# The last FFN with seven half products: the order of the side work on four engines, and one input pair moved

## What was changed

The weight sums of pair q + 1 are made at the start of pair q (before: those of q + 2, spread over pair q). GpSimd's lo parts of weights stand between the lo parts of z and not behind all of them. ScalarE's copies, gates and roundings are reordered. In the list of pairs the first input pair of the next part stands in front of a part's output pairs. Among the ordinary tiles, VectorE and ScalarE make z sooner between the parts of ht, and TensorE waits for each bank where it needs it. z is made as soon as the readers of its own buffer are done.

```diff
 PAIRS = [x for p, n in enumerate(PARTS)
-         for x in ([("in", p, c) for c in range(0 if p else STD_TILES // 2, n)]
+         for x in ([("in", p, c) for c in range(1 if p else STD_TILES // 2, n)]
+                   + [("in", p + 1, 0)] * (p + 1 < len(PARTS))
                    + [("out", p, m) for m in range(0, DC, 2)])]
...
             kind, p, n = PAIRS[q]
             if kind == "in":
-                return chunk_of(p, n) - 1 if n else None
-            return None if n else chunk_of(p + 1, 0) - 1
+                return chunk_of(p, n) - 1
+            return None if n or p < len(PARTS) - 1 else chunk_of(p + 1, 0) - 1
...
@@ gpsimd: chunk_lo_and_sums(c) is split into second_sums(c) and second_lo(c, 0..2)
-            half_lo_parts(0)
+            half_lo_parts(0, *LO_BY_POOL)
             chunk_lo_and_t1(2)
             for q, (kind, p, n) in enumerate(PAIRS):
                 c = chunk_made_before(q)
-                if c is not None and c % 2:
-                    chunk_lo_and_sums(c)
-                if q + 1 < len(PAIRS):
-                    half_lo_parts(q + 1)
-                if c is not None and c % 2 == 0:
+                if c is None:
+                    half_lo_parts(q + 1, *LO_BY_POOL)
+                elif c % 2 == 0:
                     chunk_lo_and_t1(c)
+                    half_lo_parts(q + 1, *LO_BY_POOL)
+                else:
+                    second_sums(c)
+                    if kind == "in":
+                        half_lo_parts(q + 1, LEFT_A11, LEFT_S3)
+                        second_lo(c, 0)
+                        half_lo_parts(q + 1, LEFT_A12)
+                        second_lo(c, 1)
+                        second_lo(c, 2)
+                        half_lo_parts(q + 1, LEFT_A22)
+                    else:
+                        for i in range(3):
+                            second_lo(c, i)
+                        half_lo_parts(q + 1, *LO_BY_POOL)
...
@@ scalar, an input pair
-                    if odd:
+                    if c is not None:
                         chunk_hi(c)
                     if kind == "in":
                         copy_half(q, LEFT_A11, 0, p1, 2)
-                        half_hi(q + 1, 0)
+                        half_hi(q + 1, 0, 1)
                         if odd:
                             sums_hi(c, 0)
-                        half_hi(q + 1, 1)
+                        copy_half(q, LEFT_S1, 3, p5, 1)
+                        half_hi(q + 1, 2)
                         if odd:
                             sums_hi(c, 1)
-                        elif c is not None:
-                            chunk_hi(c)
-                        copy_half(q, LEFT_S1, 3, p5, 1)
-                        half_hi(q + 1, 2, 3)
-                        copy_a21(q + 2)
+                        half_hi(q + 1, 3)
                         copy_half(q, LEFT_S2, 0, u2, 5)
-                        half_hi(q + 1, 4)
...
                         act.activation(gate_back, c22, ACT.Silu).then_inc(gated, 1)
+                        half_hi(q + 1, 4, 5)
...
                         act.activation(gate_front, c21, ACT.Silu).then_inc(gated, 1)
-                        half_hi(q + 1, 5, 6)
+                        copy_a21(q + 2)
+                        half_hi(q + 1, 6)
...
@@ vector
+                def z_free(c):
+                    done = 4 * (c // 2)
+                    if c % 2:
+                        v.wait_ge(ft_lo_done, done - 1)
+                    else:
+                        v.wait_ge(t_sum, done)
+                        v.wait_ge(ft_lo_done, done - 3)
...
                 ht_part(0)
+                std_up(0)
                 ht_part(1)
-                std_up(0)
+                std_up(1)
                 ht_part(2)
-                std_up(1)
                 ht_part(3)
...
@@ vector, an input pair
+                        left_sum(q + 1, 0, 1, 2, 3)
                         half(LEFT_S1)
...
                         v.tensor_tensor(c11, bank[1][:, 0:H], p1, ALU.add).then_inc(combined, 1)
-                        left_sum(q + 2, 0, 1)
                         half(LEFT_S2)
...
                         v.tensor_tensor(c22, bank[0][:, 0:H], t7, ALU.add).then_inc(combined, 1)
                         half_lo(q + 1, LEFT_S2)
-                        left_sum(q + 2, 2)
...
-                        v.wait_ge(ft_lo_done, 4 * (c // 2))
+                        z_free(c)
...
                         half_lo(q + 1, LEFT_S4)
-                        left_sum(q + 2, 3)
                         continue
...
@@ vector, an output pair: the same four sums, of q + 1, one in front of each of the first three
@@ updates of x and the fourth behind the third
...
@@ tensor
-                for n in (1, 3):
-                    pe.wait_ge(z_made, n // 2 + 1)
                 for s in range(SLOTS):
                     unit_ready("in10", SLOTS + s)
                     if s % 2 == 0:
                         bank_ready("in10", SLOTS + s)
+                    else:
+                        pe.wait_ge(z_made, s // 2 + 1)
...
-                    late = kind == "out" and n == 0
+                    made = 4 * (chunk_of(p + 1, 0) // 2)
+                    late = kind == "out" and n == 0 and p == len(PARTS) - 1
+                    need = {LEFT_A11: 3, LEFT_S3: 2, LEFT_A12: 1, LEFT_S2: 0} if kind == "out" and n == 0 and not late else {}
...
                     for j in range(len(ALONE) if late else 0, BLOCKS):
+                        if j in need:
+                            pe.wait_ge(ft_lo_done, made - need[j])
                         half_ready(q, j)
```

More of the change, by code:

```diff
@@ L564, in lo_part, with half_lo_parts @@
                                    ALU.subtract).then_inc(lo_done, 1)
-            def half_lo_parts(q):
-                for j in LO_BY_POOL:
+            def half_lo_parts(q, *blocks):
+                if q >= len(PAIRS):
+                    return
+                for j in blocks:
                     pool.wait_ge(s_hi, BLOCKS * q + j + 1)
@@ L586, in chunk_lo_and_t1, with second_sums @@
                 z_lo(c % 8, FRONT, z_pair[0][:, FRONT], f_hi, f_lo, 4 * (c // 2) + 1)
-            def chunk_lo_and_sums(c):
-                done, row = 4 * (c // 2), (c - 1) % 8
+            def second_sums(c):
+                done = 4 * (c // 2)
                 pool.wait_ge(z_made, c + 1)
@@ L598, in chunk_lo_and_sums, with second_lo @@
                                    ALU.subtract).then_inc(t_sum, 1)
-                z_lo(row, slice(0, T), t13[:], ft_hi, ft_lo, done + 3)
-                z_lo(row + 1, slice(0, T), z_pair[1][:], f_hi, f_lo, done + 2)
-                z_lo(row + 1, slice(0, T), t42, ft_hi, ft_lo, done + 4)
+            def second_lo(c, which):
+                done, row = 4 * (c // 2), (c - 1) % 8
+                if which == 0:
+                    z_lo(row, slice(0, T), t13[:], ft_hi, ft_lo, done + 3)
+                elif which == 1:
+                    z_lo(row + 1, slice(0, T), z_pair[1][:], f_hi, f_lo, done + 2)
+                else:
+                    z_lo(row + 1, slice(0, T), t42, ft_hi, ft_lo, done + 4)
             for u in range(SLOTS):
@@ L677, in _ @@
             chunk_lo_and_t1(0)
-            chunk_lo_and_sums(1)
-            half_lo_parts(0)
+            second_sums(1)
+            for i in range(3):
+                second_lo(1, i)
+            half_lo_parts(0, *LO_BY_POOL)
             chunk_lo_and_t1(2)
@@ L682, in _ @@
                 c = chunk_made_before(q)
-                if c is not None and c % 2:
-                    chunk_lo_and_sums(c)
-                if q + 1 < len(PAIRS):
-                    half_lo_parts(q + 1)
-                if c is not None and c % 2 == 0:
-                    chunk_lo_and_t1(c)
+                if c is None:
+                    half_lo_parts(q + 1, *LO_BY_POOL)
+                elif c % 2 == 0:
+                    chunk_lo_and_t1(c)
+                    half_lo_parts(q + 1, *LO_BY_POOL)
[9 more added lines that the diff above has]
+                    else:
+                        for i in range(3):
+                            second_lo(c, i)
+                        half_lo_parts(q + 1, *LO_BY_POOL)
             pool.wait_ge(rb_ready, 2)
@@ L1050, in last_ffn @@
                 refill("in10", 0)
-                ht_part(1)
                 refill("in10", 1)
-                chunk_hi(0)
                 std_gate(1)
                 refill("in10", 2)
-                ht_part(2)
+                chunk_hi(0)
+                ht_part(1)
                 refill("in10", 3)
                 chunk_hi(1)
+                sums_hi(1, 0)
+                sums_hi(1, 1)
+                ht_part(2)
                 ht_part(3)
                 copy_a21(0)
-                sums_hi(1, 0)
-                sums_hi(1, 1)
                 std_gate(2)
                 half_hi(0, 0, 1, 2, 3)
-                copy_a21(1)
                 chunk_hi(2)
                 std_gate(3)
-                half_hi(0, 4, 5, 6)
```

(21 more changed lines are left out.)

## The computation

```python
def swiglu(h, w_in, w_out):
    gate, up = jnp.split(h @ w_in, 2, axis=-1)
    return (jax.nn.silu(gate) * up) @ w_out
...
        h = modulate(rmsnorm(x, norm_ffn_g[i]), sh2, sc2)
        x = x + g2[:, None, :] * swiglu(h, w_ffn_in[i], w_ffn_out[i])
```

## The kernel as it stood

| | |
|---|---|
| median of three runs | 1710.9 us |
| profiled execution | 1716.17 us, span 1714.4 us, granted clock 0.976 |
| TensorE busy | 1631.3 us (95%) |
| VectorE, ScalarE, GpSimd busy | 1002.9 us (58%), 679.9 us (40%), 819.8 us (48%) |
| the last FFN | from about 1284 to 1699 us of the span |

### One profiled run, no edit

The page is one execution under the profiler, slowest core; times in us unless marked ns, Lnnn a source line. Parts: engine busy times, 40 slices in busy tenths (PEclk is TensorE's granted clock), DMA queues, the critical chain, the costliest instruction groups (busy, mean ns, idle before and its releaser), DMA issues.

```text
span 1714.4 us, 23953 instructions
## 1 busy us (share of the span) xinstructions
PE 1631.3 (95%) x8298; PEld 1372.8 (80%) x8298; DVE 1002.9 (58%) x1650; ACT 679.9 (40%) x1066; POOL 819.8 (48%) x496
## 2 busy tenths in 40 slices
PE   8999989999999999999999999999998889789887
PEld 6785778878788888888888888888887889779876
DVE  6899778876663434433563533516357467557556
ACT  6333534344443222222433323323334545554544
POOL 5998243342434444344524333334244654765662
PEclk9999999999999999999999999999999989999988
DMA  9352376375456575565523232222231223233211
GB/s 384 103 200 62 99 252 233 132 271 175 160 197 210 182 258 196 172 211 178 185 63 109 76 95 74 81 89 86 62 89 59 75 87 99 74 87 92 82 59 65
DMA packets 65468, 234.03 MB, mean 137 GB/s; under 512 B 7265, under 2 KB 7265, under 8 KB 65121
## 3 DMA queue, kind: packets, MB, share of 16 engines
q1 hardware_dynamic: 65376, 232.82, 40.9%
HBM read 230.69 MB, written 2.10 MB: 136 GB/s over the span
## 4 chain that ended last, share of the span: by engine, by line
PE 42%; issue 24%; POOL 22%; DVE 7%; ACT 2%; DMA 1%; POOLq 0%; DVEq 0%; ACTq 0%
PE bank L1971 13%; PE bank L1972 13%; PE bank L1973 13%; POOL w_lo L563 11%; POOL w_lo L570 2%; POOL cv_acc L648 2%; POOL ft_lo L576 1%; POOL f_lo L576 1%; DVE mods_ring L1334 1%; DVE f_lo L1358 1%; POOL cv_y L630 1%; POOL diag L642 1%; POOL sq L642 1%; PE bank L2002 1%; PE bank L2006 1%
## 5 line engine op out<-in xcount | busy, mean ns | idle before, releaser
L563 POOL TENSOR_TENSOR w_lo<-w_raw,w_hi 128x1024 fp32r<-128x1024 f32 x208 | 500.3, 2412 | 700.7 <-ACT w_hi L704 689.2
L1971 PE MATMUL bank<-h_hi,w_hi 128*128 128x512 f32 (+1 forms) x1168 | 437.9, 375 | 29.9 <-DVE over_h_lo L1760 23.3
L1973 PE MATMUL bank<-h_hi,w_lo 128*128 128x512 f32 (+1 forms) x1168 | 434.2, 372 | 0.0
L1972 PE MATMUL bank<-h_lo,w_hi 128*128 128x512 f32 (+1 forms) x1168 | 433.9, 371 | 0.0
L704 ACT ACTIVATE w_hi<-w_raw 128x1024 fp32r<-128x1024 f32 x204 | 214.7, 1052 | 190.6 <-PE bank L1973 173.8
L1971 PEld LDWEIGHTS bank<-h_hi,w_hi 128*128 128x128 f32 x1168 | 221.6, 190 | 71.2 <-POOL w_lo L570 24.3
L1972 PEld LDWEIGHTS bank<-h_lo,w_hi 128*128 128x128 f32 x1168 | 221.9, 190 | 38.4 <-issue 1.2
L1973 PEld LDWEIGHTS bank<-h_hi,w_lo 128*128 128x128 f32 x1168 | 222.1, 190 | 37.6
L570 POOL TENSOR_TENSOR w_lo<-w_raw,w_hi 128x512 fp32r<-128x512 f32 (+1 forms) x90 | 112.8, 1255 | 139.3 <-ACT w_hi L1014 139.3
L1971 PE MATMUL bank<-f_hi,w_hi 128*128 128x512 f32 (+1 forms) x472 | 171.7, 364 | 3.6 <-POOL f_lo L576 1.7
L1334 DVE CUSTOM_DVE_ANT_0 mods_ring<-mods_ring,c_all 128x1024 f32<-128x1024 f32 x144 | 168.7, 1216 | 8.6 <-DMA mods_ring<-w_mods_in 7.6
(11 more groups left out here) (349 smaller groups left out, 2956.4 us busy)
## 6 DMA issues: line engine op xcount, KB each, us to landing
mods_ring<-w_mods_in SPq DMA_DIRECT2D x152, 512.0 KB, 5.9
w_raw<-ff_in_in SPq DMA_DIRECT2D x88, 512.0 KB, 3.6
w_raw<-ret_in SPq DMA_DIRECT2D x64, 512.0 KB, 3.5
w_raw<-ff_out_in SPq DMA_DIRECT2D x32, 512.0 KB, 3.6
w_raw<-cv_ab_in SPq DMA_DIRECT2D x16, 512.0 KB, 6.8
w_raw<-ff_tail_in SPq DMA_DIRECT2D x16, 384.0 KB, 3.0
w_raw<-cv_g_in SPq DMA_DIRECT2D x8, 512.0 KB, 4.2
w_raw<-cv_out_in SPq DMA_DIRECT2D x8, 512.0 KB, 3.6
```

Of the source, the lines that this page charges most:

```text
L563: pool.tensor_tensor(w_lo[:, s, :], w_raw[:, s, :], w_hi[:, s, :].bitcast(F32), ALU.subtract).then_inc(lo_done, 1)
L1971: pe.matmul(out, w_h, m_h, start=start, stop=False, skip_group_check=onto)
L1972: pe.matmul(out, w_h, m_l, start=False, stop=False, skip_group_check=onto)
L1973: return pe.matmul(out, w_l, m_h, start=False, stop=stop, skip_group_check=onto)
```

## Measured

Run time went down by 4.3%.

The kernel after takes 1637.27 us (1634.57 to 1638.14, 4 runs) against 1710.28 us of the kernel before beside it: a ratio of 0.9573, 95% interval 0.9555 to 0.9591, or 73.0 us less. The forecast was 1669 us, 1654 to 1688: the direction held, the size did not.

What follows compares the result with a forecast made beforehand. The prediction took the order of work to bound the kernel, with TensorE waiting for data and no engine full. Input pairs 38 us and ordinary tiles 4 us gave 1710.9 - 42 = 1669 us, range 1654 to 1688.

Steps and rivals of the forecast that it cites:

- The prediction's reading of the bottleneck: Input pairs: TensorE has work but not data, no engine is full; order costs two input pairs 5.6 us.
- the term for the output pairs: Output pairs: they stay as they are, so they add nothing to the predicted gain.
- The input pairs' bound: Eighteen input pairs as nine couples, each losing 5.6 us: a gain of at most 50 us.
- The discount: Input pairs: 38 of at most 50 us expected, for shorter look-ahead and VectorE and GpSimd meeting more closely.
- The ordinary tiles: Ordinary tiles: TensorE's 5.52 us wait for z goes, but pair 0 may wait for its sums: 4 us gained.
- The strongest way to the other side: All 30 pairs: sum, rounding, lo part become a loop TensorE waits for, 1 us more each: 1741 us; slower: 0.04.

## Review

### Why the prediction was right in the cause and wrong in the size

**The main cause.** VectorE made the weight sums of the pair after next in front of c22, and the first of them, S3, had to wait for a lo part that GpSimd made behind all its sums and lo parts of z. TensorE needs c22, the sum with which VectorE frees its bank, so it stood still: 23.3 us for c22 alone, and it ran at half clock behind that. With the change undone in both of these orders (VectorE's sums, GpSimd's lo parts) and kept in everything else, the kernel took 1702.3 us instead of 1637.27: 65.0 us, against 73.0 for the whole change. The other way round, with the sums alone moved in the old kernel, it took 1668.2 us, 43.2 less. So this one wait is worth 43 to 65 us, by what else is in the kernel. The two orders are substitutes. With only the sums moved back the kernel took 1660.2 us, as GpSimd's early lo part cut S3's wait from 32.5 to 9.6 us; with only GpSimd's order put back it took 1641.55 us, as nothing in front of c22 waited for GpSimd any more. Of the two orders, the place of the sums is the larger cause: with GpSimd's old order it is worth 60.8 us (1702.3 less 1641.55), with the new one 22.9.

**The prediction's reading of the bottleneck was right.** It said that TensorE has the work but not the data, that no engine is full, and that S3 in front of c22 is what to remove. After the change TensorE has no wait left for c22 (23.3 us before) or t7 (9.4 us).

**What failed first is the term for the output pairs.** The prediction said that output pairs stay as they are and put them at nothing. In the profiled executions they took 137.5 us before and 116.9 after: 20.6 us, the largest part of the miss. The reason is a stretch that was read wrongly: 422 matmuls in 53.50 us, 0.127 us each, at a granted clock of 0.94, were taken for output pairs at TensorE's undisturbed pace. The stretch begins just behind the waits of the first output pair for z's lo parts (2.91, 0.30 and 0.56 us), so it hides these waits; its clock of 0.94 is a mean, with 26 matmuls at half clock behind the waits; and its last 16 us are input pairs. The prediction named the 10.1 us of waits for z's lo parts, and the input pair that was to hide them, but no term of its sum held them. After the change 2.4 us of them are left, and the first two output parts run without a stop, 38.90 us each instead of 48.20 and 48.00.

**The input pairs' bound came out, by luck.** The prediction let nine couples of input pairs lose 5.6 us each, 50 us at most; all of them together gained 49.8. But a couple fell from 25.1 us on average to 19.5, not from 27.30 to 21.7: the couple that was read is 2.2 us longer than the mean, and the pace of 0.127 us made the target 2.2 us too long (0.116 was measured). The two errors cancelled.

**The discount was not needed.** The prediction cut these 50 us to 38, for a shorter look-ahead and for VectorE and GpSimd meeting more closely. After the change TensorE is busy in 78.10 of the 78.10 us of the eight input pairs in the middle, so nothing was lost to that; VectorE's busy time in the last FFN even fell, from 260.8 to 255.3 us.

**The ordinary tiles gave 8 us, not 4.** The prediction let pair 0 wait for its sums after an earlier start. The pairs start at 1327.9 us instead of 1335.8, and pair 0 does not wait. With 49.8 for 38, 20.6 for nothing and 8.0 for 4, the profiled executions differ by 78.4 us where the sum had 42.

**The second cost of a wait** has no term of its own in the sum. In the last FFN TensorE's idle time fell by 48.5 us, and its busy time, for the same 2629 matmuls to within one, by 29.9 us: 16.6 in the input pairs, 10.9 in the output pairs and 2.4 in the ordinary tiles. In the kernel before, the pairs have nine stretches in which matmuls start 0.21 us apart, and each stands behind a wait: six behind c22 waits of 3.3 to 3.6 us, three behind waits of 2.9 us for z's lo parts. In the kernel before with only the c22 waits filled with matmuls whose result nobody reads, the input pairs ran at a clock of 1.00 throughout, the output parts stayed at 0.92 to 0.93, and the whole kernel got 5.7 us faster with 168 matmuls more. How the 29.9 us divide between the waits was not taken apart further.

The Trainium skill's page "TensorE: Matmul & The Clock Gate", in "HAM oscillation — how this bites in real kernels", tells of such a cost: waits for data put TensorE back to the low clock, and the next stretch of work pays for it. The trace agrees in the main: behind a wait of 3.54 us the matmuls started 0.21 us apart for 3.2 us, then 0.12 us apart; only the first 0.9 us behind the wait still ran at the full clock.

**The strongest way to the other side did not occur**: sums only one pair ahead did not become a loop that TensorE waits for. They wait only for a lo part that TensorE needs for the pair in hand anyway; in the trace S3 starts with no idle time in front of it, and TensorE waits for no sum.

What stays open: the rest of the change has no fixed price. With both orders undone it is worth 11 us (1702.3 against 1713.65 us of the kernel before beside it), some 8 of which are the ordinary tiles, by the trace. Once the sums are moved, everything else in the change is worth 30.9 us (1668.2 to 1637.27 us). The waits for z's lo parts are a large part of the difference: with the sums alone moved they are still 9.4 us, in waits of up to 2.9; with the whole change they are 2.4. GpSimd's order and the moved input pair seem to stand in for each other there (with only the first undone these waits are 2.6 us, with only the second 4.9), but the two were not undone together with the sums in their new place. That either is worth a few microseconds alone (1641.55 and 1643.02 against 1637.27 us) is not shown, as the intervals overlap. ScalarE's order was not tried alone.

### What to carry to other kernels

On an engine that works in order, work for later must never stand in front of an instruction that frees a bank for TensorE if it can wait for a third engine: prepare only as far ahead as the inputs are sure to be there. A wait of some 3 us on TensorE cost more than itself here, so take the pace for a forecast from a stretch whose granted clock is 1.00, and do not read a mean of 0.94 as a pace. Let a stretch begin and end where the kind of work does: one that begins just behind a wait hides the wait and keeps what follows from it. Before undoing parts one at a time, ask whether two of them break the same wait: each then looks cheap alone, and only both together show what it was worth.

### What was not expected of the hardware

That waits for data cost TensorE more than half of their own length again in busy time (29.9 us beside 48.5 us of idle time), much of it at half clock. Many short waits did not do this: with only the sums put back, c21 waits of at most 1.1 us and others left the pairs' clock at 0.99 (1660.2 us), while nine c22 waits of up to 3.6 us brought it to 0.92 (1702.3 us). The length of a single wait does not decide it: the kernel after has one stretch of half clock left, 16 matmuls in the last output part, behind waits of 1.83, 0.29 and 0.62 us that come close together.

Some VectorE instructions also last longer beside GpSimd, in both kernels. In the kernel before (start, us):

```profile
1300.28 4.77 POOL L563 TENSOR_TENSOR w_lo<-w_raw,w_hi 128x1024 fp32r<-128x1024 f32 x2 [16.28 <-ACT w_hi L704]
...
1303.21 2.13 DVE L1708 TENSOR_TENSOR c_all<-h_raw 128x256 f32<-128x256 f32 x1
```

A subtraction of 256 elements that takes 0.43 us elsewhere took 2.13 us; it ended at 1305.34, 0.3 us after GpSimd's instruction of 2.4 us had ended (1305.05). That GpSimd is the cause is read from these times alone and was not tried. In the pairs it does not show: VectorE's instructions of 256 elements there have means of 0.41 to 0.48 us in the kernel before.
